# The compressed attention path in fuller tiles, and its shared keys copied by a DMA

**Trace summary.** One profiled execution on the slowest core, in us unless ns is written; L12 is line 12 of the kernel. 1 busy time (PEld: TensorE's weight loads), 2 busy tenths in 40 slices (PEclk: granted clock), 3 DMA queues, 4 the chain that ended last, 5 costly groups with the idle time before them and its releaser, 6 DMA issues.

```text
span 1851.0 us, 22866 instructions
## 1 busy us (share of the span) xinstructions
PE 1713.6 (93%) x9192; PEld 1191.3 (64%) x9192; DVE 957.7 (52%) x1806; ACT 631.0 (34%) x1119; POOL 54.5 (3%) x63
## 2 busy tenths in 40 slices
PE   7999877999998689989999999999999899989998
PEld 6665633444676334437646778888888784688886
DVE  5882400102444001026477586888766857685555
ACT  2142121112231111123267545222223525755443
POOL 2000000000000000000002000000000101200000
PEclk8999889999999899999999989999999898989999
DMA  9987799999947999993110113445544130034540
GB/s 383 403 324 324 290 396 421 421 421 421 412 172 322 411 409 421 417 422 154 69 46 1 39 53 137 159 184 201 206 182 182 49 134 24 27 123 171 182 160 23
DMA packets 62900, 430.05 MB, mean 232 GB/s; under 512 B 6592, under 2 KB 10816, under 8 KB 10944
## 3 DMA queue, kind: packets, MB, share of 16 engines
q1 hardware_dynamic: 62784, 428.48, 57.8%
HBM read 427.40 MB, written 1.05 MB: 231 GB/s over the span
## 4 chain that ended last, share of the span: by engine, by line
PE 70%; DMA 11%; DVE 11%; ACT 5%; issue 2%; SPq 1%; POOL 0%; DVEq 0%; ACTq 0%; POOLq 0%
PE bank L292 13%; PE bank L1148 12%; PE bank L296 9%; PE bank L298 9%; PE bank L297 9%; DMA ring<-in_ws_dram 8%; DMA work<-in_ws_dram 3%; PE bank L331 3%; PE bank L2192 3%; DVE ring_halves L2582 3%; ACT work_halves L2575 2%; PE bank L2233 2%; PE bank L2210 2%; DVE work L438 1%; PE bank L636 1%
## 5 line engine op out<-in xcount | busy, mean ns | idle before, releaser
L296 PE MATMUL bank<-work_halves 128*128 128x512 f32 (+1 forms) x1088 | 395.2, 363 | 11.8 <-DVE HH_halves L3228 5.5
L298 PE MATMUL bank<-work_halves,ring_halves 128*128 128x512 f32 (+1 forms) x1088 | 387.1, 356 | 0.0
L297 PE MATMUL bank<-HH_halves,work_halves 128*128 128x512 f32 (+1 forms) x832 | 287.8, 346 | 0.0
L1148 PE MATMUL bank<-ring,work 128*32 128x512 f32 (+2 forms) x848 | 259.5, 650 | 22.0 <-DMA work<-in_ws_dram 12.4
L1148 PE MATMUL bank<-work 128*32 128x512 f32 (+2 forms) x688 | 223.3, 642 | 32.2 <-DMA ring<-in_ws_dram 17.6
L296 PEld LDWEIGHTS bank<-work_halves 128*128 128x128 f32 x1088 | 208.3, 191 | 46.8 <-DVE HH_halves L3228 6.1
L298 PEld LDWEIGHTS bank<-work_halves,ring_halves 128*128 128x128 f32 x1088 | 208.1, 191 | 28.4
L2582 DVE TENSOR_TENSOR ring_halves<-ring,work_halves 128x2048 fp32r<-128x2048 f32 (+1 forms) x69 | 154.6, 2257 | 43.7 <-ACT work_halves L2575 43.7
L297 PEld LDWEIGHTS bank<-HH_halves,work_halves 128*128 128x128 f32 x832 | 160.4, 193 | 20.0 <-issue 1.7
L1431 DVE TENSOR_TENSOR work<-work,bank 128x512 f32<-128x512 f32 x14 | 9.6, 688 | 301.9 <-PE bank L1148 301.9
L1148 PEld LDWEIGHTS bank<-ring,work 128*32 128x32 f32 (+2 forms) x848 | 75.4, 139 | 106.5 <-issue 99.4
(11 more groups left out here) (382 smaller groups left out, 2528.7 us busy)
## 6 DMA issues: line engine op xcount, KB each, us to landing
ring<-in_ws_dram SPq DMA_DIRECT2D x280, 1024.0 KB, 10.0
work<-in_ws_dram SPq DMA_DIRECT2D x124, 1024.0 KB, 18.0
con<-in_con_dram SPq DMA_DIRECT2D x1, 1177.0 KB, 30.2
XX<-in_xT_dram SPq DMA_DIRECT2D x1, 1024.0 KB, 9.9
XX<-in_cT_dram SPq DMA_DIRECT2D x1, 1024.0 KB, 20.7
out_dram<-XX SPq DMA_DIRECT2D x1, 512.0 KB, 3.6
out_dram<-XX SPq DMA_DIRECT2D x2, 256.0 KB, 2.5
par<-in_par_dram SPq DMA_DIRECT2D x1, 338.0 KB, 2.8
```

The costliest lines, as they stand in the source:

```text
L296: pe.matmul(out, l[0], r[0], start=start, stop=False)
L297: pe.matmul(out, l[0], r[1], start=False, stop=False)
L298: return pe.matmul(out, l[1], r[0], start=False, stop=stop)
L1148: m = pe.matmul(b[c, :], left[:, k, c], ring_of(self.w[i])[:, 512 * k:512 * k + 512], start=first and k == 0, stop=last and k == 3, skip_g ...
```

**Starting point.**

- time, median of three runs (lowest, highest): 1854.37 us (1847.89, 1854.49)
- profiled execution, its time: 1852.77 us
- profiled execution, its span: 1851.0 us
- TensorE matmul busy: 1713.6 us, 93% of the span
- VectorE busy: 957.7 us, 52%
- ScalarE busy: 631.0 us, 34%
- GpSimd busy: 54.5 us, 3%
- chain that ended last, by engine: PE 70%, DMA 11%, DVE 11%, ACT 5%
- granted TensorE clock, mean over the span: 0.961 of full

**Computes.**

```python
def mla_q(cq):
    q = _heads(_rms_norm(cq, mla_q_norm) @ w_uq, C_HEADS)      # 256 -> 8 x (64 + 32)
    return q[..., :C_NOPE_DIM], q[..., C_NOPE_DIM:]
def mla_kv(ckv):
    ckv = _rms_norm(ckv, mla_kv_norm)
    return _heads(ckv @ w_uk, C_HEADS), _heads(ckv @ w_uv, C_HEADS)
q_c_nope, q_c_rope = mla_q(c_q)
q_c_rope = _apply_rope(q_c_rope, cos32, sin32)
k_c_nope, v_c = mla_kv(c_kv)
k_c_rope = _apply_rope(c_kr[:, :, None, :], cos32, sin32)[:, :, 0, :]
...
s = einsum('bqhd,bshd->bhqs', q_nope, k_nope) + einsum('bqhr,bsr->bhqs', q_rope, k_rope)
```

**Change tried.** Queries come in six tiles of 128 rows: four with the plain parts of two heads each, two with the rotary parts of four heads each; the weights are laid out for it on the host. The plain parts go straight to their heads in two evictions of 64 rows; a rotary tile is held in a part of the value tile (qR) and rotated with one matmul for four heads, and VectorE adds each head's part into its place. In layer 0 GpSimd copies the unrotated context columns of the rotary rows. Keys come two heads to a tile and are evicted in two halves. The shared keys are copied by a DMA on the queue that loads the weights, issued once the last projection has used its weights.

```diff
-    for m in range(32):
-        if m < 16:
-            r[64 + m + 16, m] = -1.0
+    for m in range(P):
+        if m % 32 < 16:
+            r[m + 16, m] = -1.0
         else:
-            r[64 + m - 16, m] = 1.0
+            r[m - 16, m] = 1.0
...
-    a = np.zeros((P, 256), np.float32)
-    a[64:96] = angles(32).T[np.arange(32) % 16]
+    a = angles(32).T[np.arange(P) % 16]
...
+                self.qR = [self.vC[:, i, :] for i in range(2)]
...
-                for h, b in enumerate((0, 1, 6, 3, 7, 0)):
-                    ro.put(b, "uq", h)
-                    self.events.append(("uq", h))
+                for i, b in zip((4, 5, 0, 1, 2, 3), (0, 1, 6, 3, 7, 0)):
+                    ro.put(b, "uq", i)
+                    self.events.append(("uq", i))
...
-                self.rots = [[work[:, WORK - 2 * CW + 1024 * i + 512 * j:WORK - 2 * CW + 1024 * i + 512 * j + 512] for j in range(2)] for i in range(2)]
-
-                rest = [("rot", 0), ("uq", 6), ("uq", 7), ("rot", 2), ("uk", 0), ("uk", 1), ("rot", 4), ("uk", 2), ("uk", 3), ("rot", 6)]
-                rest += [("uk", h) for h in range(4, 8)] + [("uv", i) for i in range(4)]
+                self.rots = [[work[:, WORK - 2 * CW + 512 * i + 256 * j:WORK - 2 * CW + 512 * i + 256 * j + 256] for j in range(2)] for i in range(2)]
+
+                rest = [("rot", 0), ("uk", 0), ("rot", 1), ("uk", 1), ("uk", 2), ("uk", 3)] + [("uv", i) for i in range(4)]
                 if self.last:
                     pairs = [(0, 0), (0, 2), (0, 1), (0, 3), (1, 0), (1, 2), (1, 1), (1, 3)] + [(q, c) for q in range(2) for c in range(4, 8)]
-                    share = [3, 3, 2, 2, 2, 2, 2, 2]
+                    share = [2, 2, 1, 1, 1, 1, 1, 1]
...
-                st.wait_ge(pool, "rope", "kr")
-                st.wait_ge(pool, "proj", "vB")
-                st.wait_ge(pool, "cos", "kB")
-                pool.tensor_copy(self.rows32(self.kC), bc(self.rows32(self.kr), 8)).then_inc(st.pool("shared keys"), 1)
-                st.wait_ge(pool, "shared keys")
+                if not self.last:
+                    for i in range(2):
+                        st.wait_ge(pool, "evicted", ("uq", 4 + i))
+                        for j in range(4):
+                            t = pool.tensor_copy(self.qC[64:96, 4 * i + j, 256:512], self.qR[i][32 * j:32 * j + 32, 256:512])
+                        t.then_inc(st.pool("context queries", i), 1)
...
+            def sync_keys(self, sp):
+                self.st.wait_ge(sp, "rope", "kr")
+                self.st.wait_ge(sp, "proj", "vB")
+                sp.dma_start(self.rows32(self.kC), bc(self.rows32(self.kr), 8)).then_inc(s_keys[self.l], 16)
...
-                    h, key = ev[1], ("uq", l)
+                    i, key = ev[1], ("uq", l)
                     w = k8(ring_of(key)[:, 0:1536], 768)
-                    b = bank_of(pe, st, self.ro, "uq", h)
+                    b = bank_of(pe, st, self.ro, "uq", i)
                     loaded(pe, key)
                     st.wait_ge(pe, "evicted", ("cq1", 0))
-                    mms(pe, b[0:96, 0:NQ], [(w[:, k, 96 * h:96 * h + 96], self.cq[:, k, 0:NQ]) for k in range(2)]).then_inc(st.pe("uq", h), 1)
-                    if h == 7:
-                        st.at["used", key] = st.at["uq", 7]
+                    mms(pe, b[:, 0:NQ], [(w[:, k, P * i:P * i + P], self.cq[:, k, 0:NQ]) for k in range(2)]).then_inc(st.pe("uq", i), 1)
+                    if i == 3:
+                        st.at["used", key] = st.at["uq", 3]
                 elif ev[0] == "uk":
-                    h, key = ev[1], ("ukv", l)
-                    b = bank_of(pe, st, self.ro, "uk", h)
+                    i, key = ev[1], ("ukv", l)
+                    b = bank_of(pe, st, self.ro, "uk", i)
                     loaded(pe, key)
                     st.wait_ge(pe, "evicted", ("ckv", 0))
...
-                    h, rr = ev[1], slice(64, 96)
-                    b = bank_of(pe, st, self.ro, "rot", h)
-                    st.wait_ge(pe, "evicted", ("uq", h))
-                    st.wait_ge(pe, "evicted", ("uq", h + 1))
-                    mms(pe, b[rr, :].rearrange("p (h n) -> p h n", h=2), [(con_("rot32", rr, 0, 32), self.qC[rr, h:h + 2, 0:256])]).then_inc(st.pe("rot", h), 1)
+                    i = ev[1]
+                    b = bank_of(pe, st, self.ro, "rot", i)
+                    st.wait_ge(pe, "evicted", ("uq", 4 + i))
+                    mms(pe, b[:, 0:256], [(con_("rot32"), self.qR[i][:, 0:256])]).then_inc(st.pe("rot", i), 1)
...
                     lq, lk = self.qC[0:96, h - 8, qs], self.kC[0:96, h - 8, ks]
-                    st.wait_ge(pe, "qrope", (h - 8) // 2 * 2)
-                    st.wait_ge(pe, "evicted", ("uk", h - 8))
-                    st.wait_ge(pe, "shared keys")
+                    st.wait_ge(pe, "evicted", ("uq", (h - 8) // 2))
+                    st.wait_ge(pe, "qrope", h - 8)
+                    if q >= 2:
+                        st.wait_ge(pe, "context queries", (h - 8) // 4)
+                    st.wait_ge(pe, "evicted", ("uk", (h - 8) // 2))
+                    pe.wait_ge(s_keys[self.l], 16)
...
                 st, NQ, h = self.st, self.n, ev[1]
                 if ev[0] == "uq":
+                    b = bank[self.ro.of["uq", h][0]]
                     st.wait_ge(act, "uq", h)
-                    act.activation(self.qC[0:96, h, 0:NQ], bank[self.ro.of["uq", h][0]][0:96, 0:NQ], ACT.Copy,
-                                   scale=96.0 ** -0.5).then_inc(st.act("evicted", ("uq", h)), 1)
+                    if h < 4:
+                        act.activation(self.qC[0:64, 2 * h, 0:NQ], b[0:64, 0:NQ], ACT.Copy, scale=96.0 ** -0.5)
+                        act.activation(self.qC[0:64, 2 * h + 1, 0:NQ], b[64:128, 0:NQ], ACT.Copy, scale=96.0 ** -0.5).then_inc(st.act("evicted", ("uq", h)), 1)
+                    else:
+                        act.activation(self.qR[h - 4][:, 0:NQ], b[:, 0:NQ], ACT.Copy, scale=96.0 ** -0.5).then_inc(st.act("evicted", ("uq", h)), 1)
                 elif ev[0] == "uk" and h % 2 == 0:
+                    b = bank[self.ro.of["uk", h][0]]
                     st.wait_ge(act, "uk", h)
-                    act.activation(self.kC[0:64, h, :], bank[self.ro.of["uk", h][0]][0:64, :], ACT.Copy).then_inc(st.act("evicted", ("uk", h)), 1)
+                    act.activation(self.kC[0:64, 2 * h, :], b[0:64, :], ACT.Copy)
+                    act.activation(self.kC[0:64, 2 * h + 1, :], b[64:128, :], ACT.Copy).then_inc(st.act("evicted", ("uk", h)), 1)
                 elif ev[0] == "uv":
+                    if h < 2:
+                        st.wait_ge(act, "qcos", h)
+                        st.wait_ge(act, "rot", h)
+                        if not self.last:
+                            st.wait_ge(act, "context queries", h)
                     st.wait_ge(act, "uv", h)
                     act.activation(self.vC[:, h, :], bank[self.ro.of["uv", h][0]][:, :], ACT.Copy).then_inc(st.act("evicted", ("uv", h)), 1)
 
...
+                    b = bank[self.ro.of["uk", h][0]]
                     st.wait_ge(dve, "uk", h)
-                    dve.tensor_copy(self.kC[0:64, h, :], bank[self.ro.of["uk", h][0]][0:64, :]).then_inc(st.dve("evicted", ("uk", h)), 1)
+                    dve.tensor_copy(self.kC[0:64, 2 * h, :], b[0:64, :])
+                    dve.tensor_copy(self.kC[0:64, 2 * h + 1, :], b[64:128, :]).then_inc(st.dve("evicted", ("uk", h)), 1)
                 elif ev[0] == "rot":
-                    rr = slice(64, 96)
-                    a1, a2 = [k8(t[rr, :], 256) for t in self.rots[h // 2 % 2]]
-                    pv = k8(bank[self.ro.of["rot", h][0]][rr, :], 256)
-                    if h >= 4:
-                        st.wait_ge(dve, "qrope", h - 4)
-                    st.wait_ge(dve, "evicted", ("uq", h))
-                    st.wait_ge(dve, "evicted", ("uq", h + 1))
-                    dve.tensor_tensor(a1, self.qC[rr, h:h + 2, 0:256], bc(con_("cos32", rr), 2), MUL).then_inc(st.dve("qcos", h), 1)
+                    a1, a2 = self.rots[h]
+                    st.wait_ge(dve, "evicted", ("uq", 4 + h))
+                    dve.tensor_tensor(a1, self.qR[h][:, 0:256], con_("cos32"), MUL).then_inc(st.dve("qcos", h), 1)
                     st.wait_ge(dve, "rot", h)
-                    dve.tensor_tensor(a2, pv, bc(con_("sin32", rr), 2), MUL).then_inc(st.dve("evicted", ("rot", h)), 1)
+                    dve.tensor_tensor(a2, bank[self.ro.of["rot", h][0]][:, 0:256], con_("sin32"), MUL).then_inc(st.dve("evicted", ("rot", h)), 1)
                     st.wait_ge(dve, "qcos", h)
                     st.wait_ge(dve, "evicted", ("rot", h))
-                    dve.tensor_tensor(self.qC[rr, h:h + 2, 0:256], a1, a2, ADD).then_inc(st.dve("qrope", h), 1)
+                    for i in range(4):
+                        rr = slice(32 * i, 32 * i + 32)
```

(37 more changed lines are left out.)

**Forecast.** In the second block's attention TensorE was taken as nearly never idle, with the chain of waits through it. Credits of 6 us (layer 0), 7 (layer 1) and 2 (copy) made 15 us, 1839 us; forecast 1840 us, range 1831 to 1850.

**Outcome.** Change in run time: -0.89%.

The changed kernel takes 1836.69 us, median of four runs (1832.68 to 1838.02), against 1853.78 us for the kernel before (four runs): 17.1 us less, a ratio of 0.9911 with a 95% interval of 0.9886 to 0.9937. The profiled execution took 1838.02 us with a span of 1836.2 us, 14.8 us under the span before, so it shows most of the difference but not all.

A forecast was written before the change was run, and what follows sets the result against it.

The forecast's parts named there:

- Layer 0: 10.8 us of TensorE work go: Layer 0's attention: fewer tiles save 3.6 us on queries, 4.2 on keys, 3 on rotations, 10.8 in all; 6 credited.
- a busy VectorE beside gaps of TensorE: Layer 0: VectorE is busy 9.29 of 10 us while TensorE has gaps, so not all 10.8 us are cashed.
- Layer 1: 9 us of TensorE work go: Layer 1's attention: estimated savings of 1.8 us on queries, 4.2 on keys, 3 on rotations, 9 in all; 7 credited.
- The copy's block of VectorE: Layer 1's attention: the DMA copy frees VectorE's rotary add, which gates the first softmax; some 3 us, 2 credited.
- The way to the other side: Both layers: less filler, TensorE idles, half clock gives back 10 us, later ScalarE evictions more; 1858 us, no separate chance.
- The halved query evictions on ScalarE add a little: Second block's attention: extra half-height evictions on ScalarE add a little time; no size given.

**Why the prediction was right, and where its terms were off.**

I forecast 1840 us, in a range of 1831 to 1850, and the kernel took 1836.69. The measured gain has two causes. The first is TensorE's removed columns. Put back over the same attention steps, with every other engine's work left as changed, they cost 8.7 us by the medians (1845.39 against 1836.69) and 7.1 us by the trace: 3.3 us in layer 0's first eight steps and 3.4 us in steps 4 to 7 of layer 1, but only 0.4 us in layer 1's steps 0 to 3. The second is the end of a stall at the head of layer 1's attention, with the half clock behind it: steps 0 to 3 fell from 27.23 us at a mean clock of 0.81 to 20.03 us at full clock, and 6.8 of these 7.2 us are not columns.

That the sum came so near is partly luck. I credited columns with 13 us (6 + 7) where the trace shows 7.1, and the copy with 2 us where the end of the stall and the new layout together gave the other 8.6 of the 15.7 us by which these stretches are shorter. The two errors nearly cancel.

- *Layer 0: 10.8 us of TensorE work go, of which I credit 6.* The work removed came to 10.6 us; the layer's eight steps fell by 4.7 us, from 34.64 to 29.91. The reason given, a busy VectorE beside gaps of TensorE, held only after the change: in the stretch that I had read TensorE was busy 9.74 of 10 us and had hardly any gaps. With the columns gone, TensorE was busy 25.39 of 29.91 us, and the chain that ended last runs through VectorE from 923.8 to 935.1 us and mostly through TensorE behind that. Of the 4.7, the columns are 3.3; the other 1.5 us go with the new layout, in which VectorE is 3.7 us less busy, and were not isolated.
- *Layer 1: 9 us of TensorE work go, of which I credit 7.* Steps 4 to 7, where TensorE had been busy 20.93 of 20.93 us, fell by 3.8 us with four key tiles fewer, and 3.4 of them came back with the columns. In steps 0 to 3 the columns were worth 0.4 us at full clock. This term was too big as a price of columns, by about 3 us.
- *The copy's block of VectorE: about 3 us in layer 1, of which I credit 2.* This is the term that was mis-sized, both ways. With the shared keys copied by the DMA alone, in the old tiles, the kernel was 4.7 us faster and steps 0 to 3 fell by 5.5; with the fuller tiles in place the same DMA copy is worth 1.4 us in these steps (21.43 with GpSimd's copy, 20.03 with the DMA) and no difference that the medians can tell (1837.46 against 1836.69). I had read the wait and the low clock, but priced only the block's length and not the half clock behind it.
- *Why the two halves of the change do not add: tiles alone took 5.8 us out of these four steps, the DMA alone 5.5, both together 7.2.* In the old layout the third piece of the compressed path that is handed to step 0 (the eighth query head) waited for a bank. VectorE emptied that bank only after its blocked add, the two maxima of the softmax (L2489) and most of a rotation (L2476, L2478), as the timeline of the kernel before shows. TensorE idled 2.75 us, and half clock followed: the first two steps ran at 0.69, the next two at 1.00 again.

```profile
1531.84 0.69 DVE L2489 TENSOR_REDUCE small<-bank 128x1 f32<-128x512 f32 x1
...
1532.64 0.68 DVE L2489 TENSOR_REDUCE small<-bank 128x1 f32<-128x512 f32 x1
...
1533.55 0.68 DVE L2476 TENSOR_TENSOR work<-work,con 32x512 f32<-32x512 f32 x1
...
1534.27 0.69 DVE L2478 TENSOR_TENSOR work<-bank,con 32x512 f32<-32x512 f32 x1
```

```profile
1528.49:1545.07 16.58, 13.83 (x38) 5.37 (x37) 12.96 (x24) 6.28 (x16) 3.04 (x1) 0.69 0.17 65
1545.07:1555.72 10.65, 10.65 (x69) 5.28 (x68) 7.96 (x18) 5.58 (x16) 0.00 (x0) 1.00 0.00 0
```

Moving only that piece to a free bank, with the copy and every instruction left, took 3.4 us out of the four steps and 4.4 us out of the median. The fuller tiles take that piece out of step 0, and the DMA takes out the block. Either ends the wait of 2.75 us, though with the tiles alone the clock still fell (0.84 over the four steps), so the second of them finds little left. How much of the tiles' part in these steps is the order of the pieces and how much VectorE's lighter rotation (4.9 us in place of 8.2 in layer 0) stays open: with the old columns and GpSimd's copy, but the new layout, the four steps took 21.85 us.

- *The way to the other side: the clock falls in both layers, 1858 us.* The terms given for it, ten microseconds more at half clock in each layer, make 10 us or 1849; the other 9 us, for later evictions, had no working. In layer 0 the clock did fall, to 0.87 in a stretch of 10 us and 0.94 over the eight steps. At most 0.06 x 29.91 = 1.8 us, an estimate, lie in that. In layer 1 it rose to full.
- *The halved query evictions on ScalarE add a little.* They do: TensorE waits 0.42 us in layer 0 and 0.21 us in layer 1 for them ahead of the first scores.

The block itself is between two instructions that both read SBUF. VectorE's add, with both inputs there, took 3.12 us beside GpSimd's copy and 0.43 without it, while the multiply just ahead of it, with one input in PSUM, ran its 0.42 us inside the copy. The Trainium skill, SBUF — State Buffer, section "Who interferes with whom", says so: a VectorE instruction with two SBUF inputs contends with a GpSimd instruction that reads SBUF, and the later one waits for the whole of the other. The trace agrees: the add began 0.76 us after the copy and ended 0.29 us behind it.

**What to carry to other kernels.**

Price a piece of filler work by the step it stands in: in steps that TensorE filled, four removed tiles were worth 3.4 us, in steps that waited for the softmax the removed columns were worth 0.4. When a row shows a wait and a low clock behind it, look for the bank or buffer through which the wait reaches the engine; here one piece moved to a free bank was worth 4.4 us, nearly as much as the faster copy in the same tiles (4.7). Two remedies for one stall are not to be added up.

**What the runs showed of the hardware that was not expected.**

TensorE's clock went to its lower level without a long wait: in layer 0 of the changed kernel, TensorE's longest waits in the eight steps were 1.7 and 1.1 us, and matmuls there ran at the lower of the two levels (1.2 of 2.4 GHz) for part of 930 to 950 us. Where the columns were put back and kept TensorE 32.20 of 33.17 us busy in the same steps, the clock stayed at full. The longest wait alone does not tell when the clock falls: in layer 1 of the changed kernel it stayed at full over four steps with a wait of 1.42 us, while in the kernel before with one piece in another bank the longest wait was 0.70 us and the clock was at half from 1541.5 to 1544.9 us. What it goes by stays open. Stretches of the changed kernel and of the one with the piece moved:

```profile
938.00:940.00 2.00, 2.00 (x15) 1.34 (x13) 1.47 (x3) 1.37 (x6) 0.00 (x0) 0.50 0.00 0
```

```profile
1541.50:1544.90 3.40, 3.40 (x7) 0.91 (x6) 3.20 (x6) 2.88 (x7) 0.00 (x0) 0.50 0.01 2
```

VectorE's short fp32 instructions are priced by columns, not rows. Groups of VectorE in the changed kernel and then in the one before, 915 to 960 us:

```profile
L2499 DVE TENSOR_TENSOR work<-work 32x256 f32<-32x256 f32 x8 | 3.3, 418 | 0.4
...
L2492 DVE TENSOR_TENSOR work<-work,con 128x256 f32<-128x256 f32 x2 | 0.8, 417 | 0.0
```

```profile
L2476 DVE TENSOR_TENSOR work<-work,con 32x512 f32<-32x512 f32 x4 | 2.7, 682 | 0.1
```

An add of 32 rows costs what a multiply of 128 rows does, so rotating four heads in a tile is cheap, and putting them back head by head is the dearest part (3.3 of 4.9 us). In layer 0 of the changed kernel these eight adds lie on the chain that ended last, so they are the next thing to look at there.
